# One encoder layer with routed experts: running sums opened with zero rows, first and last weight transfers in smaller pieces, a shared last normalisation

**Profiler page.** How to read it: one execution, slowest core, us unless ns; L and a number is a source line. 1 busy time by engine, 2 the same in 40 slices (tenths; PEclk the granted TensorE clock), 3 DMA queues, 4 the chain that set the end, 5 groups by cost and what they waited for, 6 DMA issues and landing times.

```text
span 1187.1 us, 19742 instructions
## 1 busy us (share of the span) xinstructions
PE 1071.5 (90%) x7910; PEld 465.4 (39%) x7911; DVE 364.4 (31%) x1196; ACT 165.4 (14%) x374; POOL 31.2 (3%) x26
## 2 busy tenths in 40 slices
PE   9999999999988868999976669999979979989975
PEld 8668548653333213333322113333323323333321
DVE  0816231255322213333311113333313313333314
ACT  1123200311111101111100001111101101111111
POOL 0520000000000000000000000000000000000000
PEclk9999999999998889999997879999989979998998
DMA  9973264668999999999999999999999999699994
GB/s 335 366 265 142 72 283 177 258 238 350 408 435 431 431 434 426 439 426 437 427 434 431 428 435 428 437 427 437 426 431 433 430 435 414 259 431 435 431 432 205
DMA packets 35072, 445.12 MB, mean 375 GB/s; under 512 B 3760, under 2 KB 5040, under 8 KB 21264
## 3 DMA queue, kind: packets, MB, share of 16 engines
q1 hardware_dynamic: 32304, 439.85, 88.0%
q10 hardware_dynamic: 2752, 5.04, 1.3%
HBM read 443.84 MB, written 1.05 MB: 375 GB/s over the span
## 4 chain that ended last, share of the span: by engine, by line
PE 70%; DMA 24%; DVE 2%; another core or an unknown queue 2%; issue 1%; SPq 0%; ACT 0%; DVEq 0%
PE bank L794 24%; DMA ring<-in_w_gu 14%; PE bank L830 12%; DMA ring<-in_w_down 9%; PE bank L488 8%; PE bank L749 6%; PE bank L503 6%; PE bank L736 3%; PE bank L676 2%; PE bank L742 1%; PE bank L583 1%; PE bank L805 1%; DMA ring<-in_w_mq 1%; PE bank L810 1%; PE bank L789 1%
## 5 line engine op out<-in xcount | busy, mean ns | idle before, releaser
L794 PE MATMUL bank<-ring,wk 128*32 128x512 f32 x3264 | 401.9, 646 | 91.1 <-DMA ring<-in_w_gu 91.1
L794 PEld LDWEIGHTS bank<-ring,wk 128*32 128x32 f32 x3264 | 112.7, 118 | 355.6 <-issue 306.3
L830 PE MATMUL bank<-ring,wk 128*32 128x512 f32 x1632 | 203.6, 596 | 5.1 <-DMA ring<-in_w_down 5.1
L1430 DVE TENSOR_SCALAR wk<-bank 128x256 f32<-128x256 f32 x51 | 21.6, 424 | 566.4 <-PE bank L794 566.4
L749 PE MATMUL bank<-wk 64*128 64x512 f32 x416 | 103.3, 615 | 0.7 <-ACT wk L1031 0.7
L488 PE MATMUL bank<-ring 128*128 128x256 f32 x448 | 98.0, 380 | 1.3 <-issue 0.8
L830 PEld LDWEIGHTS bank<-ring,wk 128*32 128x32 f32 x1632 | 62.0, 109 | 72.6 <-issue 44.9
L488 PEld LDWEIGHTS bank<-ring 128*128 128x128 f32 x448 | 84.6, 190 | 13.2 <-issue 1.9
L1023 ACT ACTIVATE wk<-wk 128x256 f32<-128x256 f32 x51 | 21.2, 416 | 489.1 <-DVE wk L1430 489.1
L503 PE MATMUL bank<-ring 128*128 128x512 f32 x160 | 69.3, 593 | 0.0
L749 PEld LDWEIGHTS bank<-wk 64*128 64x128 f32 x416 | 35.8, 186 | 69.2 <-issue 67.6
(11 more groups left out here) (276 smaller groups left out, 689.6 us busy)
## 6 DMA issues: line engine op xcount, KB each, us to landing
ring<-in_w_gu SPq DMA_DIRECT2D x60, 4096.0 KB, 34.7
ring<-in_w_down SPq DMA_DIRECT2D x30, 4096.0 KB, 38.2
ring<-in_w_gu SPq DMA_DIRECT2D x8, 2048.0 KB, 12.5
ring<-in_w_in SPq DMA_DIRECT2D x4, 2048.0 KB, 24.7
ring<-in_w_down SPq DMA_DIRECT2D x4, 2048.0 KB, 7.3
ring<-in_w_ck SPq DMA_DIRECT2D x2, 2048.0 KB, 24.3
ring<-in_w_cv SPq DMA_DIRECT2D x2, 2048.0 KB, 14.5
ring<-in_w_out SPq DMA_DIRECT2D x2, 2048.0 KB, 14.0
```

Of the source, the lines that this page charges most:

```text
L794: ins = mm(hidden(g), xg[:, kk, c, :], gate_and_up(w[:, kk, :], g), start=False, stop=2 * c + kk == KT - 1, skip_group_check=True)
L830: ins = mm(strip(7, 2 * d + b), actT[:, b, 2 * c + gg, :], wd[:, gg, b, 512 * d:512 * d + 512], start=c == 0 and gg == 0 and b == 1, stop= ...
```

**Starting point.**

| what | value |
|---|---|
| time, median of 3 runs | 1186.8 us |
| profiled execution, its own time | 1188.93 us |
| its span in the profile | 1187.1 us |
| TensorE (PE) busy | 1071.5 us, 90% of the span |
| VectorE (DVE) busy | 364.4 us, 31% |
| ScalarE (ACT) busy | 165.4 us, 14% |
| DMA | 445.12 MB, mean 375 GB/s; 424 to 439 GB/s in most of the 40 slices of the experts' part |
| chain of work that ended last | PE 70%, DMA 24%, DVE 2% |

**Task.**

```python
h = layer_norm(ALPHA * h + hybrid_mixer(h), ln1_g, ln1_b)      # window attention and mLSTM
h = layer_norm(ALPHA * h + memory_cross_attention(h, mem), ln2_g, ln2_b)
h = layer_norm(ALPHA * h + moe_ffn(h), ln3_g, ln3_b)

def moe_ffn(x2):                                # 256 tokens, 32 experts, 4 for each token
    logits = x2 @ w_router + b_router
    top_vals, top_idx = lax.top_k(logits, 4)
    gates = softmax(top_vals)
    # for each expert e, on the tokens that chose it:
    h = x2[tok] @ w_gu[e] + b_gu[e]             # 1024 x 2048 weights
    g, u = min(h[:, :1024], 7), clip(h[:, 1024:], -7, 7)
    y = ((u + 1) * (g * sigmoid(1.702 * g))) @ w_down[e] + b_down[e]   # 1024 x 1024
    # the output of a token is the sum of gate * y over its four experts
```

**Modification.** The sums are opened by one-row matmuls of bf16 zeros, and the scaled residual is added ahead of the last expert. The selected experts are marked by a replacing match ahead of the indices; the second half of the second block's normalised rows goes through TensorE and ScalarE and no longer through GpSimd. The number of the first expert's passes and the third expert's index are made ahead of the other tables, and two words are read for the first transfer. The third and the fourth expert, and two thirds of the last one, are loaded in 2 MB pieces, the last 2 MB in two halves; the last two experts' passes stand outside the loop. In the last normalisation one chain serves both blocks, the first block is scaled and shifted by TensorE, and the stores come when it is ready, the first block's first. A few semaphores are merged.

```diff
+        rstd_diag = wk[:, 1664:1664 + P]
+        others = wk[:, 448:512].rearrange("p (t e) -> p t e", t=TT)
...
+        no_rows = wk[0:1, 2688:2944].bitcast(BF16)
...
                     else:
                         wait_unit(sp, "logit")
                         sp.wait_ge(x2_ready, 1)
+                        sp.wait_ge(high_ready, 1)
                 load_piece_of_expert(e, c)
 
...
+            def load_last_pieces(e, i, used):
+                at = UNIT_SLOT[UNITS_PER_EXPERT + i]
+                src = w_gu[bass.ds(e, 1), i].rearrange("o p n -> (o p) n") if i < 2 else w_down[bass.ds(e, 1)].rearrange("o p n -> (o p) n")
+                sp.wait_ge(chunk_used[2 * i], used)
+                sp.nop(nofuse=True)
+                sp.dma_start(slot_words(at), src[:, 0:SLOT]).then_inc(slot_landed[at], 16)
+                sp.wait_ge(chunk_used[2 * i + 1], used)
+                sp.nop(nofuse=True)
+                done = unit_landed[UNITS_PER_EXPERT + i]
+                if i < 2:
+                    sp.dma_start(slot_words(at + 1), src[:, SLOT:2 * SLOT]).then_inc(done, 16)
+                else:
+                    sp.dma_start(slot_words(at + 1)[:, 0:half], src[:, SLOT:SLOT + half]).then_inc(half_landed, 16)
+                    sp.dma_start(slot_words(at + 1)[:, half:SLOT], src[:, SLOT + half:2 * SLOT]).then_inc(done, 16)
+
+            def load_later(e0, ending=False):
 
...
+                        if ending and u == UNROLL - 1 and i > 0:
+                            load_last_pieces(experts[u], i, passes_till[u])
+                            continue
                         sp.wait_ge(chunk_used[2 * i], passes_till[u])
...
+            def load_in_pieces(e, u, i, used):
+                at = UNIT_SLOT[u * UNITS_PER_EXPERT + i]
+                src = w_gu[bass.ds(e, 1), i].rearrange("o p n -> (o p) n") if i < 2 else w_down[bass.ds(e, 1)].rearrange("o p n -> (o p) n")
+                for h in range(2):
+                    sp.wait_ge(chunk_used[2 * i + h], used)
+                    sp.nop(nofuse=True)
+                    landed = unit_landed[u * UNITS_PER_EXPERT + i] if h else slot_landed[at]
+                    sp.dma_start(slot_words(at + h), src[:, h * SLOT:h * SLOT + SLOT]).then_inc(landed, 16)
+
+            sp.wait_ge(own_ready, 1)
+            used_by_first = sp.value_load(npass_i[0:1, 0:1], min_val=1, max_val=SEQ // SLOTS)
+            sp.wait_ge(eid_ready, 1)
+            third = sp.value_load(eid_i[0:1, UNROLL:UNROLL + 1], min_val=0, max_val=N_EXP - 1)
+            load_in_pieces(third, 0, 0, used_by_first)
             sp.wait_ge(tables_ready, 1)
-            with sp.Fori(1, LOOPS) as it:
+            used_by_second = sp.value_load(cum_i[0:1, 1:2], min_val=1, max_val=MAX_PASSES)
+            fourth = sp.value_load(eid_i[0:1, UNROLL + 1:UNROLL + 2], min_val=0, max_val=N_EXP - 1)
+            for i in range(1, UNITS_PER_EXPERT):
+                load_in_pieces(third, 0, i, used_by_first)
+            for i in range(UNITS_PER_EXPERT):
+                load_in_pieces(fourth, 1, i, used_by_second)
+            with sp.Fori(2, LOOPS - 1) as it:
                 load_later(it * UNROLL)
+            load_later((LOOPS - 1) * UNROLL, ending=True)
 
             sp.wait_ge(chunk_used[0], sp.value_load(cum_i[0:1, N_EXP - UNROLL:N_EXP - UNROLL + 1], min_val=1, max_val=MAX_PASSES))
             sp.dma_start(ln3p, ln_p[2:3].to_broadcast([P, 2 * D])).then_inc(ln_landed[2], 16)
-            for t in range(TT):
-                sp.wait_ge(final_ready, t + 1)
-                sp.dma_start(out[t * P:(t + 1) * P, :], res[:, t, :]).then_inc(stored, 16)
+            sp.wait_ge(final_ready, 2)
+            sp.dma_start(out[0:P, :], normal_rows).then_inc(stored, 16)
+            sp.wait_ge(last_ready, 2)
+            sp.dma_start(out[P:2 * P, :], res[:, 1, :]).then_inc(stored, 16)
             sp.wait_ge(stored, 16 * TT)
...
-
-            low_cols, high_cols = res[:, 1, 0:512], res[:, 1, 512:D]
+            nc.gpsimd.memset(scatT, 0.0).then_inc(scT_ready, 1)
+
+            low_cols = res[:, 1, 0:512]
             pool.wait_ge(ln_landed[1], 16)
             pool.wait_ge(scaled_rows, 1)
-            nc.gpsimd.tensor_tensor(low_cols, low_cols, lnp[:, D:D + 512], ALU.add)
-            pool.wait_ge(scaled_rows, 2)
-            nc.gpsimd.tensor_tensor(high_cols, high_cols, lnp[:, D + 512:2 * D], ALU.add).then_inc(x2_ready, 1)
+            nc.gpsimd.tensor_tensor(low_cols, low_cols, lnp[:, D:D + 512], ALU.add).then_inc(x2_ready, 1)
...
             def open_sum(t, d):
-                mm(psum[2 * t + d][:], scaled_ident, res[:, t, d * 512:(d + 1) * 512], start=True, stop=False, skip_group_check=True)
+                mm(psum[2 * t + d][:], no_rows[:, 0:P], no_rows, start=True, stop=False, skip_group_check=True)
+
+            def add_rows(t, d):
+                mm(psum[2 * t + d][:], scaled_ident, res[:, t, d * 512:(d + 1) * 512], start=False, stop=False, skip_group_check=True)
 
             banks = open_unit("co_t0")
             out_projection(0, 0, banks[0])
...
+            mm(psum[5][:], ident, lnp[:, D + 512:2 * D], start=True, stop=False)
+            pe.wait_ge(spread_ready, 1)
+            pe.wait_ge(centred, 2)
+            mm(psum[5][:], rstd_diag, res[:, 1, 512:D], start=False, stop=True).then_inc(high_ready, 1)
             pe.wait_ge(normed, TT + 1)
-            for d in range(2):
-                open_sum(0, d)
-            keep_warm(1)
             pe.wait_ge(sel_ready, 1)
...
             ins.then_inc(counts_ready, 1)
+            pe.wait_ge(scT_ready, 1)
+            open_sum(0, 0)
+            open_sum(0, 1)
...
+                        pe.wait_ge(high_taken, 1)
...
             wait_taken(pe, "logit")
             open_sum(1, 0)
+            open_sum(1, 1)
             pe.wait_ge(xrows_ready, 1)
             transpose_gathered()
-            open_sum(1, 1)
...
+                    if ending and c >= 2:
+                        if c % 2 == 0:
+                            pe.wait_ge(slot_landed[s], 16 * (front_loads[s] + 3))
+                        else:
+                            pe.wait_ge(unit_landed[u * UNITS_PER_EXPERT + c // 2], it * 16 + 16)
+                        return slot_words(s)
                     if c % 2 == 0:
-                        pe.wait_ge(slot_landed[s], 16 * (front_loads[s] + 1))
+                        pe.wait_ge(slot_landed[s], pieces_loaded + 16 * (front_loads[s] + 1))
...
                 for c in range(4):
+                    if ending and c > 1:
+                        keep_warm(4)
...
                     if c == 1:
                         pe.wait_ge(xrows_ready, j + 2)
                         transpose_gathered()
+                    if c == 1 and ending:
+                        pe.wait_ge(half_landed, 16)
+                        wd = slot_words(chunk_slot(u, 5))
+                    else:
+                        wd = chunk(4 + c)
+                    wd = wd.rearrange("p (g b n) -> p g b n", g=2, b=2)
                     for gg in range(2):
+                        if c == 1 and gg == 1 and ending:
+                            chunk(5)
                         for d in range(2):
...
-            def all_passes(it, u):
+            def keep_warm(n):
+                for _ in range(n):
+                    mm(psum[5][:, Q:2 * Q], ident, late_c[:, 0:Q], start=True, stop=True)
...
+            with pe.Fori(0, LOOPS - 1) as it:
                 for u in range(UNROLL):
                     pe.wait_ge(tables_ready if u else own_ready, 1)
                     all_passes(it, u)
-            for u in range(N_EXP % UNROLL):
-                all_passes(LOOPS, u)
+                pe.reg_mov(pieces, 16)
+            for u in range(UNROLL):
+                if u == UNROLL - 1:
+                    for t in range(TT):
+                        for d in range(2):
+                            add_rows(t, d)
+                all_passes(LOOPS - 1, u, ending=u == UNROLL - 1)
             total = pe.snap(passes, min_val=1, max_val=MAX_PASSES)
             pe.wait_ge(y_ready, total + 1)
             pe.wait_ge(scT_ready, total + 1)
             scatter(end=True)
+            shifts = ln3p[:, D:2 * D]
+            pe.wait_ge(ln_landed[2], 16)
+            for i in range(2):
+                mm(psum[6 + i][:], ident, shifts[:, 512 * i:512 * i + 512], start=True, stop=False)
+            keep_warm(5)
+            pe.wait_ge(spread_ready, 2)
+            for i in range(2):
+                pe.wait_ge(weighted, i + 1)
+                mm(psum[6 + i][:], rstd_last, res[:, 0, 512 * i:512 * i + 512], start=False, stop=True).then_inc(shifted, 1)
...
-            af(res[:, 1, 512:D], res[:, 1, 512:D], ACT.Copy, scale=lrs[:, 1:2]).then_inc(scaled_rows, 1)
+            af(rstd_diag, ident, ACT.Copy, scale=lrs[:, 1:2]).then_inc(spread_ready, 1)
+            act_e.wait_ge(high_ready, 1)
+            af(res[:, 1, 512:D], psum[5][:], ACT.Copy).then_inc(high_taken, 1)
...
```

(102 more changed lines are left out.)

25 lines of the change are left out of this document (8 added, 17 removed).

**Forecast.** The prediction took the transfer queue, at some 430 GB/s, to bound the kernel from the first experts on. It summed 1186.8 - 1.6 (start) - 3.2 (end) - 1.0 (tail) = 1181.0 us, range 1178.3 to 1184.0.

**After the run.** Run time stayed within half a per cent, down by 0.22%.

The changed kernel takes 1184.7 us (median of 22 runs, 1181.62 to 1186.37) beside 1186.7 us of the kernel before (22 runs, 1185.78 to 1191.24). The ratio is 0.9978 with a 95% interval of 0.9972 to 0.9984: faster, by some 2 to 3 us, less than half of the 5.8 us of the forecast and outside its range.

The account below looks back on a forecast made before the run.

Parts of the forecast that it names:

- way to a slower kernel: Split transfers and unrolled last passes delay stream 3 us, lowered TensorE clock holds first store 4 us: 1188 us; slower 0.04.
- the rival: Follow-up's alternative for the stream's last stretch: the last expert's 2 MB and 1 MB transfers cost the 1.6 us; no chance given.
- Work behind the last landing: TensorE's matmuls after the last weights land: about 1.05 us remains of 4.25 us, gain 3.2 us.
- Tail: Last normalisation and stores: one Newton chain for both blocks, first block's 1.28 us pass leaves VectorE; gain about 1.0 us.
- the sharing: In the tail, the first store, issued at 1180.57 before, goes beside the second and shares its time; no separate size.
- Start: Weight stream's start: first half transfer released one of a pass's four weight blocks earlier, less a seam; gain about 1.6 us.

Follow-up runs that it names:

- after, second trace: The changed kernel run again with no edit: 1183.06 us (5 runs) beside 1187.49 us for the kernel before, ratio 0.9956.

**Why the forecast of 1181.0 us was too low.**

The forecast took 1.6 us off for an earlier start of the weight stream, 3.2 us for less work behind the last landing and 1.0 us for a shorter tail, 5.8 us in all. The time fell from 1186.7 to 1184.7 us, ratio 0.9978 (0.9972 to 0.9984). The stretches of the traces, each counted from event to event within its own trace, in us (the fixed blocks are those of the first two experts; a pause is a stretch in which no weight transfer is under way, because the blocks in the ring are still in use):

| stretch | before | after | after, second trace | before, only the last passes outside the loop |
|---|---|---|---|---|
| issue of the last fixed down block to the fourth expert's first transfer | 47.5 | 45.4 | 45.3 | 47.8 |
| from there to the landing of that expert's first 4 MB | 14.1 | 12.7 | 12.2 | 12.5 |
| from there to the first transfer behind the stream's last pause | 698.7 | 698.9 | 698.6 | 698.4 |
| from there to the last landing | 148.1 | 149.8 | 149.8 | 149.7 |
| last landing to the end of the span | 19.2 | 15.7 | 15.6 | 19.2 |

**Main cause: the gain behind the last landing came as forecast, but about half of it was paid back by the stream, which the forecast had left unchanged.** The sum of the forecast had no term for the passes that were moved; their delay stood only in its way to a slower kernel. The change moves the last two experts' passes out of the loop. While the loop runs, from 294 to 1130 us, neither trace shows an instruction transfer of 16 KB; outside it the instructions have to be fetched, and the weight transfers share the DMA engines with that. The page counts 11 such transfers before and 14 after. Two of the three new ones, packets of 1.10 us each, fall into the stream's last 35 us, the third on the last landing, which it does not delay. In the packets of the trace a 4 MB transfer ends 9.71 us after the one ahead of it; where the first new instruction transfer falls in it is 10.87 us, and the 2 MB transfer with the second one takes 5.13 instead of 4.89 us. The times at which the 16 DMA engines finish one transfer lie 0.6 us apart ahead of this and 1.8 to 2.0 us behind it. So the last landing comes 1.6 us later, counted from the end of the pause. With that move alone in the kernel before, the last stretch went from 148.1 to 149.7 us, the instruction transfers from 11 to 13, and the time from 1187.34 to 1188.53 us (ratio 1.001, 1.0001 to 1.0019). The small pieces of the last expert, the rival, are in the changed kernel and not in this one, and both take 149.7 to 149.8 us. All eight traces with these passes outside the loop, whatever else was changed, take 149.6 to 150.0 us there; the 148.1 us come from one trace. Two more experts' passes moved out ahead of the loop brought two more transfers, at 322.6 and 336.7 us, and some 1.2 us more in the stretch that they fall in, 699.9 instead of 698.4 to 698.9 us.

The Trainium skill, "Runtime: NRT & Kernel Launch", section "Instruction fetch mechanics", says that the instruction memory of an engine is refilled in blocks of 16 KiB by a DMA queue of its own, and that crossing a block is mostly hidden. The trace agrees on the blocks: 0.23 MB in 14 transfers. Hidden it is from TensorE here, which waited for weights and not for instructions; what lost 1.6 us is the weight stream beside it.

**Work behind the last landing: right.** The forecast had half of a down block, about 1.05 us, left of 4.25 us. The trace has 1.11 us, a gain of 3.1 us.

**Tail: about 1.0 us forecast, 0.2 to 0.3 us measured.** From the last of those matmuls to the end it takes 1187.1 - 1172.3 = 14.8 us before and 1180.7 - 1166.2 = 14.5 us after. The arithmetic is 1.1 us shorter: the last store is issued 10.6 us behind the last matmul instead of 11.7. But the first store, which went some 3.5 us ahead of the second, is now issued only 0.4 us ahead of it, and the span ends 4.0 us after the last issue instead of 3.05; the second store lands 3.6 us after its issue instead of 2.6. The forecast named the sharing and gave it too little.

**Start: 1.6 us forecast, 2.2 or 0.6 us measured at the transfer's issue.** The mechanism is the one that was forecast. The fourth expert's first half transfer is released one weight block earlier, and the clamp, VectorE's first step of the activation, hardly moved (0.4 us), so TensorE, which starts its first pass earlier, waits longer for VectorE's activation. What was missing is the clock. That wait was 1.12 us before and is 1.9 to 1.95 us in three traces of kernels with the new start. In one of them the granted clock stayed at 1.00 behind it, and the transfer came 2.2 us earlier. With only the start changed it fell to 0.62 in the four microseconds that followed, 16 transposes took 1.94 instead of 1.07 us, and the transfer came 0.6 us earlier. The changed kernel's own profiled execution shows a fall as well, inside the first pass (8.77 us for 64 matmuls that take 7.05), at no cost, since VectorE was being waited for. The Trainium skill, "TensorE: Matmul & The Clock Gate", Part 1, says that the gate follows how busy TensorE has been and passes half of the pulses otherwise, 1.2 instead of 2.4 GHz; the trace agrees on the two speeds, with 1.94 against 1.07 us for the same matmuls. How often the fall comes in unprofiled executions was not settled: an attempt to fill the wait with three matmuls gave 1184.25 us, 2.8 us below before, but moved two more experts' passes out of the loop for it and met a fall ahead of the first pass.

The issue is not the whole of the start. The 4 MB that begin with it land 14.1 us later in the trace of before and 12.2 to 12.7 us later in six traces with the new start; but the kernel before with only the last passes moved, whose start is the old one, has 12.5 us. Counted from the last fixed down block to this landing, the changed kernel's two traces gain 3.6 and 4.0 us on the trace of before, and the kernel with only the start changed 2.5 us, while three traces with the old start differ by 1.8 us among themselves (60.3 to 62.1 us). So what the start is worth in a typical execution is not settled by these traces.

**The sum.** From the issue of the last fixed down block to the end of the span the traces take 927.6 us before and 922.4 and 921.6 us after, 5.2 and 6.0 us less: 3.6 and 4.0 from the start, 3.5 and 3.6 behind the last landing (matmuls and tail together), less 1.6 and 1.7 in the stream. The medians give only 2.0 us over 22 runs and 4.4 us in another series of 5. The last two terms are alike in both traces and come to 1.9 us; if they are the same in the timed runs, the start is left with some 0.1 us in the one series and 2.5 us in the other, which is an estimate. By it the 5.8 us of the forecast missed the first series by 1.6 us for the stream, some 0.8 for the tail and some 1.5 for the start. The parts agree within their intervals: with the end's changes alone (pieces, shared normalisation, passes outside the loop) the kernel took 1185.81 us (ratio 0.9986, 0.9977 to 0.9995), with the start's alone and those passes outside the loop 1187.38 us (0.9996, 0.9986 to 1.0007), and both contain the passes outside the loop, which by themselves cost 1.2 us. Taken once, that is -1.2 - 0.1 - 1.2 = -2.5 us, each term known to about 1 us.

The way to a slower kernel that was written down had the split transfers and the unrolled last passes delay the stream by 3 us. Of that the half on the passes came true, with 1.6 us; the split transfers cost nothing that shows, and the first block's store was not held back by a lowered clock (its four matmuls took 1.98 us, and four of the same size 1.96 us at the full clock near 264 us in the kernel before).

**What to carry to other kernels.**

When a stream of transfers bounds the kernel, code is part of what it carries: passes that are moved out of a loop for a special last round bring their instructions in at the worst moment, so count the instruction transfers on the page before and after such a move. A gain behind the last landing is only whole if the landing itself stays where it was, so measure both from the same earlier event. And an engine that is made faster ahead of a wait waits longer in it; look at the granted clock behind that wait before the gain is booked.

**What had not been expected of the hardware.**

- Two transfers of 16 KB, 0.03 MB of 445 MB, came with a last landing that is 1.6 us later: in the packets a weight transfer ends when the last of its 16 engines does, and their finishing times lie up to 2.0 us apart once instruction transfers have come among them, 0.6 us before.
- Waits of the same length, 1.94 and 1.95 us, at the same place of the program were followed once by a granted clock of 0.62 and once by one of 1.00.
- Transfers of 2 MB instead of 4 MB for most of the last expert's weights cost the stream nothing that shows: 149.8 us against 149.7 us for its last stretch.
